# Running the first 128 prompt tokens through the trunk alone, and gathering their expert rows beside the rest

## The chip, the cores and the metric

The kernel runs on one core of a Trainium2 chip. The metric is the device time of one execution in microseconds (us), lower is better. All data are float32. TensorE (PE) multiplies, VectorE (DVE), ScalarE (ACT) and GpSimd (POOL) work on vectors, SyncE (SP) issues transfers, and sixteen DMA engines carry them.

## The reference, cut to what matters

One layer over 256 prompt tokens and 8 sample tokens (one new token for each of 8 sequences with 1024 cached keys), 264 columns in all. D_MODEL is 1024.

```
z, xbc, dt, q, k, v, iq, ik, iw, g_a, g_b = split(rms_norm(x) @ w_in)      # 81 tiles of 128 columns
xs, B, C   = silu(causal_conv(xbc))                                       # width 4
y_ssd      = chunked scan over 2 chunks of 128 tokens (state carried);  sample: one step of the recurrence
y_ssd      = grouped_rms_norm((y + d * xs) * silu(z))
y_att      = top-k sparse attention with a relative bias (prompt: 64 of <=256 keys; sample: 256 of 1025, paged)
x          = x + (sigmoid(g_a) * (y_ssd @ w_a) + sigmoid(g_b) * (y_att @ w_b)) @ w_out
h          = rms_norm(x)
# experts (PEER): 8 heads, two key sets of 128, 16 best of 16x16 sums, so 128 experts for a token
q          = h @ wq;  s = q . keys;  eidx, g = top16(s1 + s2), softmax
x          = x + sum over the 128 experts of  g * gelu(h . U[eidx]) * V[eidx]
```

The trunk (all up to h) is causal over the prompt: tokens 0 to 127 need nothing of tokens 128 to 255.

## The kernel before, in words

The work is a series of stages. Each is a block with one hand-written instruction list for each engine, semaphores between them, and a barrier of all engines at its end. Channels lie on partitions and the 264 tokens are columns, so a weight tile of 128x128 is loaded once and multiplied with 264 columns.

The stages in order: norm_in; project_attention (17 tiles of w_in); prepare_attention, choose_prompt and score_sample (indexer scores and the mask of the 64 keys); attend_prompt, with 32 steps (2 query blocks i of 128 tokens, 16 heads), between which 38 more tiles of w_in are multiplied (Projection.multiply, evacuate, convolve), and on DVE 32 rounds of max and match_replace that pick the sample's keys; time_steps; attend_sample, in which SP and POOL each issue half of the loads of 128 pages of K and V (128 KB each), SampleState updates 8 MB of recurrent state (loaded and stored), and LastGates multiplies the last 10 tiles; ssd_chunk 0 and 1; merge (w_a, w_b, w_out: 16 MB of weights, 256 products); peer_queries (wq: 8 MB, 128 products); peer.

peer handles three token tiles: 128 prompt tokens, 128 prompt tokens, and the 8 sample tokens with 16 rows of experts for each partition. Its work is 264 units (128 + 128 + 8). For a unit, POOL issues one indirect DMA that fetches for each of the 128 partitions one row of 2048 numbers of d_uv (U and V of one expert, 8 KB a row, 1 MB a unit) into one of RING = 8 slots (L1799); DVE takes the dot product with h (L1932); ACT makes gelu (L1746), the weight (L1749) and a 128x128 diagonal of the weights (L1752); PE multiplies that diagonal with the V half into acc (L1706: two products of 512 columns), which frees the slot for POOL. The experts are picked by choose() on DVE (L1831 to L1906), in five parts of 1, 2, 5, 8 and 8 heads, laid between the dots of the first tile by the table PACE. An order is nowhere computed: every engine does its list as written.

## Time and profile before

| | |
|---|---|
| median of 3 runs | 1549.29 us (1548.42 to 1551.8) |
| profiled execution | 1551.73 us |
| its span in the trace | 1550.1 us |
| busy: PE, DVE, ACT, POOL | 1265.0, 864.0, 608.0, 432.5 us |
| moved | 391.08 MB, mean 252 GB/s |

The span is divided into stages by the first and the last instruction of each. "DMA share" is the mean busy share of the sixteen DMA engines. A busy PE isn't a PE at its peak, since ends of products are modelled; what counts is how long a run of products takes from its first start to its last.

### The profile page before, as it was taken

What the parts mean: (1) busy time and instruction counts of PE and PEld (TensorE: products, weight loads), DVE (VectorE), ACT (ScalarE), POOL (GpSimd) and SP (SyncE); (2) the same over time, 40 slices, a digit from 0 to 9 for tenths busy, and PEclk for the clock granted to TensorE, in tenths of its full rate; (3) what the DMA queues carried; (4) which work ended last, traced back from release to release, by engine and by line L of the source; (5) the groups of instructions that cost most, each with busy time, mean ns of one, the idle gap of its engine ahead of it and who ended that gap; (6) DMA issues with size and microseconds to landing.
All of it is one profiled execution on the core that took longest, in us unless ns stands there. A gap on an engine that the chain in (4) does not pass through costs nothing. (4 is left out here: it accounts for less than half of the span.)

```text
span 1550.1 us, 18152 instructions
## 1 busy us (share of the span) xinstructions
PE 1265.0 (82%) x4972; PEld 768.5 (50%) x4972; DVE 864.0 (56%) x2312; ACT 608.0 (39%) x1556; POOL 432.5 (28%) x510
## 2 busy tenths in 40 slices
PE   5968999999677877699989678977976787878777
PEld 4846678777555555488878323322322322222222
DVE  1025459998192427650110798898995554544544
ACT  1125237878382414500001345443533444444443
POOL 1331002220121200000000354644787333333331
PEclk8978999999697988999999799999999999999999
DMA  4543223322387630144142799999996999999997
GB/s 157 171 156 99 80 82 122 110 96 93 129 311 288 207 106 1 67 173 169 55 158 87 313 421 400 421 421 409 397 421 284 419 422 423 421 422 422 422 422 317
DMA packets 77066, 391.08 MB, mean 252 GB/s; under 512 B 11384, under 2 KB 22168, under 8 KB 39616
## 3 DMA queue, kind: packets, MB, share of 16 engines
q0 software_dynamic: 43168, 287.34, 45.4%
q1 hardware_dynamic: 33088, 101.32, 18.8%
q10 hardware_dynamic: 736, 1.56, 0.3%
q8 instruction: 32, 0.52, 0.1%
q14 instruction: 42, 0.34, 0.1%
HBM read 378.43 MB, written 11.60 MB: 252 GB/s over the span
## 5 line engine op out<-in xcount | busy, mean ns | idle before, releaser
L1706 PE MATMUL pe_acc<-pe_uv,pe_dg 128*128 128x512 f32 (+1 forms) x1056 | 524.8, 624 | 147.5 <-ACT pe_dg L1752 143.9
L1932 DVE CUSTOM_DVE_ANT_0 pe_uv<-pe_uv,pe_hnat 128x1024 f32<-128x1024 f32 x264 | 321.4, 1219 | 195.5 <-DMA pe_uv<-d_uv,pe_idx 183.9
L1706 PEld LDWEIGHTS pe_acc<-pe_uv,pe_dg 128*128 128x128 f32 (+1 forms) x1056 | 180.1, 189 | 488.8 <-ACT pe_dg L1752 342.3
L1799 POOL DMA_INDIRECT pe_uv<-d_uv,pe_idx x256 | 319.1, 1246 | 337.4 <-PE pe_acc L1706 314.1
L180 PE MATMUL pi_ps<-xn,pi_w 128*128 128x264 f32 x944 | 226.6, 397 | 9.5 <-PEq L86 9.5
L180 PEld LDWEIGHTS pi_ps<-xn,pi_w 128*128 128x128 f32 x944 | 182.4, 197 | 42.2 <-issue 11.3
L1746 ACT ACTIVATE pe_gl<-pe_a 128x1 f32<-128x1 f32 x264 | 53.4, 202 | 351.4 <-DVE pe_a L1932 348.6
L1752 ACT ACTIVATE pe_dg<-cst,pe_w 128x128 f32<-128x128 f32 x256 | 102.8, 401 | 8.3
L1749 ACT ACTIVATE pe_w<-pe_gl,pe_gw 128x1 f32<-128x1 f32 x256 | 75.4, 295 | 31.5
L1781 POOL COPY pe_hrep<-hN 128x128 f32<-128x128 f32 x8 | 1.9, 295 | 298.0 <-POOLq L86 298.0
L1613 PE MATMUL pq_ps<-hN,pq_w 128*128 128x264 f32 x256 | 58.7, 393 | 5.7 <-DMA pq_w<-d_wq 5.7
L1498 PE MATMUL mg_pa<-Y,mg_w 128*128 128x264 f32 x256 | 58.4, 386 | 0.3 <-DVE Y L1557 0.3
L1613 PEld LDWEIGHTS pq_ps<-hN,pq_w 128*128 128x128 f32 x256 | 49.6, 194 | 14.8 <-DMA pq_w<-d_wq 6.1
L295 POOL DMA_DIRECT2D paged<-d_cik x64 | 34.3, 535 | 70.1 <-issue 70.1
L1498 PEld LDWEIGHTS mg_pa<-Y,mg_w 128*128 128x128 f32 x256 | 48.6, 190 | 8.9 <-DVE Y L1557 0.7
L225 DVE SCALAR_TENSOR_TENSOR pi_cv<-pi_raw,pi_cw,pi_cv 128x288 f32<-128x288 f32 x96 | 49.8, 519 | 3.4
L1190 DVE SCALAR_TENSOR_TENSOR ss_h<-ss_pb,ss_dtx,ss_h 128x128 f32<-128x128 f32 x128 | 35.0, 348 | 28.3 <-ACT ss_h L1177 19.1
L1544 ACT ACTIVATE mg_sq<-xT 128x264 f32<-128x264 f32 x8 | 3.4, 423 | 120.8 <-DVE xT L1571 120.8
L1831 DVE MAX8 pe_v<-pe_ps 128x8 f32<-128x128 f32 (+1 forms) x48 | 10.7, 283 | 70.1 <-PE pe_ps L1676 70.1
L243 POOL COPY pi_tail_p<-pi_raw 128x3 f32<-128x3 f32 x32 | 12.0, 375 | 132.0 <-ACT pi_raw L197 132.0
L448 DVE COPY pa_table<-pa_pt 16x384 f32<-16x384 f32 x1 | 0.5, 544 | 80.3 <-PE pa_pt L428 80.3
L275 PE MATMUL lg_ps<-xn,lg_w 128*128 128x264 f32 x160 | 41.4, 416 | 1.8 <-DMA lg_w<-d_w_in 1.3
(283 smaller groups left out, 1707.8 us busy)
## 6 DMA issues: line engine op xcount, KB each, us to landing
pi_w<-d_w_in SPq DMA_DIRECT2D x71, 512.0 KB, 3.3
mg_w<-d_w_ab SPq DMA_DIRECT2D x8, 1536.0 KB, 6.7
ss_h<-d_state SPq DMA_DIRECT2D x8, 1024.0 KB, 7.1
o_ssm_s<-ss_h SPq DMA_DIRECT2D x8, 1024.0 KB, 7.1
pq_w<-d_wq SPq DMA_DIRECT2D x16, 512.0 KB, 3.3
lg_w<-d_w_in SPq DMA_DIRECT2D x10, 512.0 KB, 6.1
paged<-d_ck POOLq DMA_DIRECT2D x32, 128.0 KB, 5.5
paged<-d_ck SPq DMA_DIRECT2D x32, 128.0 KB, 5.5
```

The costliest lines, as they stand in the source:

```text
L180: mm = pe.matmul(self.ps[:, n % BANKS, 0:T], self.w[:, n % WSLOTS, c * P:(c + 1) * P], self.k.xn[:, c, :], start=c == 0, stop=c == KD - 1)
L225: dve.scalar_tensor_tensor(out=cv, in0=self.raw[:, s, j:j + CV], scalar=self.cw[:, i, j:j + 1], in1=cv, op0=ALU.mult, op1=ALU.add).then_in ...
L275: mm = pe.matmul(self.ps[:, 0:T], self.w[:, s, c * P:(c + 1) * P], self.k.xn[:, c, :], start=c == 0, stop=c == KD - 1)
L1190: dve.scalar_tensor_tensor(out=h, in0=self.pb[:, i // 2, :], scalar=self.dtx[:, c, b:b + 1], in1=h, op0=ALU.mult, op1=ALU.add).then_inc(se ...
L1498: mm = pe.matmul(out[:, n % 2, 0:T], w[:, n % SLOTS, c * P:(c + 1) * P], rhs(c), start=c == columns[0], stop=c == columns[-1])
L1613: mm = pe.matmul(ps[:, n % WSLOTS, 0:T], w[:, n % WSLOTS, c * P:(c + 1) * P], k.hN[:, c, :], start=c == 0, stop=c == KD - 1)
L1706: mm = pe.matmul(acc[0:m, 4 * half:4 * half + 4, :], lhsT, uv[:, r, D_MODEL + half * 512:D_MODEL + (half + 1) * 512], start=False, stop=Fa ...
L1746: act.activation(gl[:, r:r + 1], a[:, r:r + 1], ACT.Gelu_apprx_tanh).then_inc(gelued, 1)
L1749: act.activation(wt[:, r:r + 1], gl[:, r:r + 1], ACT.Copy, scale=g).then_inc(weighed, 1)
L1752: act.activation(dg[:, r, :], k.ident, ACT.Copy, scale=wt[:, r:r + 1]).then_inc(diagonal, 1)
L1799: pool.indirect_dma_start(uv[:, r, :], None, k.d_uv[:], bass.IndirectOffsetOnAxis(ap=src, axis=0)).then_inc(gathered[r], 16)
L1932: dve.tensor_tensor_reduce(uv[:, r, 0:D_MODEL], uv[:, r, 0:D_MODEL], hnat[:, n, :], 1.0, 0.0, ALU.mult, ALU.add, a[:, r:r + 1]).then_inc(d ...
```

## The change

The prompt's two halves are separated. All w_in tiles are still multiplied over 264 columns at once, but their results are written into two sets of buffers (0: tokens 0 to 127; 1: tokens 128 to 255 and the sample). PARTS = ((0, 128), (128, 264)). The new order of stages is

norm_in, project_attention, prepare_attention, choose_prompt, score_sample, attend_prompt(0) with 44 tiles, time_steps with the last 6, ssd_chunk(0), merge(0) and queries(0) over 128 columns; then attend_prompt(1), attend_sample, ssd_chunk(1), merge(1), and queries(1) over 136 columns.

So w_a, w_b, w_out, wq and the keys are loaded twice, and the relative-bias tile (hankel) too. queries(0) picks the experts of head 0 for the first 128 tokens. From attend_prompt(1) on, every stage carries a list of pairs of units beside its own work: 12, 24, 7, 11 and 10 pairs, which are the 128 units of the first token tile. The other 68 pairs (128 units of the second tile and 8 of the sample) follow at the end of queries(1). A pair's dots stand in DVE's step m, its gelu, weights and diagonals in ACT's step m+1, its products in PE's step m+2 (`late`). The ring has 6 slots. The experts of the next head are picked between the dots of the current one: up to 7 of some 21 pieces behind each of the first pairs of 8. POOL issues gathers only; the page loads of attend_sample are all SP's. LastGates is gone.

```diff
         if n < XBC0:
-            act.activation(k.zs[:, n - Z0, :], ps, ACT.Silu).then_inc(self.evacuated, 1)
+            act.activation(k.zs[0][:, n - Z0, :], early, ACT.Silu)
+            act.activation(k.zs[1][:, n - Z0, :], late, ACT.Silu).then_inc(self.evacuated, 1)
...
+def late(at, m, lag):
+    return at[m - lag] if 0 <= m - lag < len(at) else []
...
-def attend_prompt(nc, k, tiles):
+def attend_prompt(nc, k, part, tiles, ex=None, pairs=()):
...
-        steps = [(i, j, half, r) for i in range(2) for j in range(2) for half in range(2) for r in range(REP)]
+        steps = [(part, j, half, r) for j in range(2) for half in range(2) for r in range(REP)]
+        at = shares(pairs, N)
+        rounds = range(SEL_S // 8) if part == 0 else ()
...
+            if part:
+                pe.wait_ge(hankel_loaded, 16)
...
+                for p in late(at, m, 2):
+                    ex.mix(pe, p)
...
+                for p in late(at, m, 0):
+                    ex.dots(dve, p)
...
+                for p in late(at, m, 1):
+                    ex.weigh(act, p)
...
-def attend_sample(nc, k):
+def attend_sample(nc, k, ex, todo):
...
+        when = shares(todo, 2 * PAGES + TS)
...
-            for i in (2 * half, 2 * half + 1):
+            for i in range(GP):
...
-            for visit in range(2 * VK):
-                load(pool, by_pool, 1, visit)
+            ex.gathers(pool, todo)
...
-def merge(nc, k):
+def merge(nc, k, part, ex=None, pairs=()):
+    (t0, t1), KB, SLOTS = PARTS[part], KI + KD, 3
...
+    at = shares(pairs, 2 * KD)
...
+class Experts:
+    RING, PAIRS = 6, 4
...
+    def gathers(self, pool, pairs):
+        end = min(2 * pairs[-1] + 2 + self.RING, self.UNITS) if pairs else self.RING
+        for u in range(self.sent, end):
+            n, i = self.tile(u)
+            if n < 2 and i % TOPK == 0:
+                pool.wait_ge(self.indexed, self.choice(u) + 1)
+            if n == 2 and i == 0:
+                pool.wait_ge(self.moved, 64)
+            if u >= self.RING:
+                pool.wait_ge(self.accumulated, u - self.RING + 1)
...
+    def dots(self, dve, p):
+        for u in (2 * p, 2 * p + 1):
...
+            dve.wait_ge(self.gathered[r], 16 * (u // self.RING + 1))
...
+            dve.tensor_tensor_reduce(self.uv[:, r, 0:D_MODEL], self.uv[:, r, 0:D_MODEL], h[:], 1.0, 0.0,
+                                     ALU.mult, ALU.add, self.a[:, p % self.PAIRS, u % 2:u % 2 + 1]
+                                     ).then_inc(self.dotted, 1)
+        c, j = self.choice(2 * p), p % 8
...
+            if j == 0:
+                self.choosing = self.choose(dve, follows)
+            if j < 4:
+                for _ in range(7):
+                    next(self.choosing, None)
...
+    def weigh(self, act, p):
+        c, q = self.choice(2 * p), p % self.PAIRS
+        act.wait_ge(self.dotted, 2 * p + 2)
+        act.activation(self.gl[:, q, :], self.a[:, q, :], ACT.Gelu_apprx_tanh).then_inc(self.gelued, 1)
...
+    def mix(self, pe, p):
+        for u in (2 * p, 2 * p + 1):
...
+            pe.wait_ge(self.diagonal, u + 1)
...
+            for half in range(2):
+                mm = pe.matmul(self.acc[0:m, half, :], self.dg[:, r, 0:m],
+                               self.uv[:, r, D_MODEL + half * 512:D_MODEL + (half + 1) * 512],
+                               start=False, stop=False, skip_group_check=True)
+            mm.then_inc(self.accumulated, 1)
...
+    ends = [0, 12, 36, 43, 54, 64]
+    pairs = [list(range(a, b)) for a, b in zip(ends, ends[1:])]
...
+                    attend(nc, k, prompt)
+                    ex = Experts(nc, last, k)
+                    queries(nc, k, ex, 0, [])
...
+                    attend_prompt(nc, k, 1, [], ex, pairs[0])
+                attend_sample(nc, k, ex, pairs[1])
...
+            ssd_chunk(nc, k, 1, ex, pairs[2])
+            merge(nc, k, 1, ex, pairs[3])
...
+            queries(nc, k, ex, 1, pairs[4])
```

ACT's list in the attention of the second query block before: between the exp of one head (L787) and the next stand the tiles of the projection, here gates (L200) and a convolved tile (L204).

```order
L787 ACT_TABLE_LOAD
L787 ACTIVATE ap_p,ap_st<-ap_l,ap_st 128x256
L795 ACTIVATE ap_pt<-ap_pst 128x256
L801 ACTIVATE yatt<-ap_pso 64x128
L200 ACT_TABLE_LOAD
L200 ACTIVATE gate<-pi_ps 128x264
L204 ACT_TABLE_LOAD
L204 ACTIVATE xbc<-pi_cv 128x288
```

The same place now, in attend_prompt(1): L778 is the exp, L1723 the gelu of a pair, L1733 its two weights and L1739 its two diagonals.

```order
L778 ACT_TABLE_LOAD
L778 ACTIVATE ap1_p,ap1_st<-ap1_l,ap1_st 128x256
L786 ACTIVATE ap1_pt<-ap1_pst 128x256
L792 ACTIVATE yatt1<-ap1_pso 64x128
L1723 ACT_TABLE_LOAD
L1723 ACTIVATE pe_gl<-pe_a 128x2
L1733 ACTIVATE pe_w<-pe_gl,pe_gw 128x1 x2
L1739 ACTIVATE pe_dg<-cst,pe_w 128x128 x2
```

The projection's tiles have left this place, and a pair with a table load of its own stands in 12 of the 16 steps.

PE's list of one page visit in the first part of attend_sample before: transposes of the pages (L1331), logits (L1316), and two spreads for the state (L1167).

```order
L1331 MATMUL as_tr<-cst,paged 128x128 x8
L1316 MATMUL as_pl<-as_kt,as_qd 32x128 x8
L1167 MATMUL ss_pb<-cst,xbc 128x128 x4
L1167 MATMUL ss_pc<-cst,xbc 128x128 x4
L1331 MATMUL as_tr<-cst,paged 128x128 x8
```

The same visit now, with the four products of a pair (L1761) behind it.

```order
L1341 MATMUL as_tr<-cst,as_kv 128x128 x8
L1326 MATMUL as_pl<-as_kt,as_qd 32x128 x8
L1188 MATMUL ss_pb<-cst,xbc1 128x128 x4
L1188 MATMUL ss_pc<-cst,xbc1 128x128 x4
L1761 MATMUL pe_acc<-pe_uv,pe_dg 128x512 x4
L1341 MATMUL as_tr<-cst,as_kv 128x128 x8
```

The transposes of the next visit stand behind the pair's products, which wait for the pair's diagonals.

## Rows read from the trace of the kernel before

**Rows 1.** The page's 40 equal slices of the span, GB/s in each.

```profile
GB/s 157 171 156 99 80 82 122 110 96 93 129 311 288 207 106 1 67 173 169 55 158 87 313 421 400 421 421 409 397 421 284 419 422 423 421 422 422 422 422 317
```

**Rows 2.** Windows by stage: length, busy time (x instructions) by engine, PEclk, DMA share, GB/s.

```profile
199.00:392.00 193.00, 188.40 (x880) 149.90 (x880) 165.53 (x385) 139.06 (x290) 32.12 (x96) 0.98 0.31 101
392.00:412.00 20.00, 15.60 (x68) 13.57 (x68) 3.74 (x15) 7.54 (x13) 0.00 (x0) 0.76 0.19 57
412.00:566.00 154.00, 114.02 (x873) 82.34 (x873) 70.70 (x421) 64.44 (x179) 34.37 (x64) 0.85 0.73 254
566.00:607.00 41.00, 29.86 (x201) 22.64 (x201) 27.71 (x56) 16.74 (x45) 0.00 (x0) 0.84 0.01 1
607.00:653.00 46.00, 36.30 (x264) 27.90 (x264) 29.44 (x66) 23.27 (x60) 0.00 (x0) 0.92 0.06 24
653.00:784.00 131.00, 121.19 (x528) 101.82 (x528) 34.06 (x56) 8.49 (x18) 0.00 (x0) 0.96 0.34 129
784.00:848.00 64.00, 58.72 (x256) 49.62 (x256) 5.13 (x9) 6.26 (x16) 0.00 (x0) 0.95 0.43 148
848.00:1150.00 302.00, 236.68 (x576) 93.60 (x576) 272.06 (x860) 125.99 (x357) 166.06 (x125) 0.97 0.96 394
1150.00:1200.00 50.00, 33.15 (x64) 11.74 (x64) 34.81 (x50) 16.69 (x50) 38.04 (x17) 0.93 0.77 314
1200.00:1520.00 320.00, 255.01 (x529) 88.82 (x528) 159.24 (x262) 137.84 (x403) 122.51 (x128) 1.00 1.01 422
```

**Rows 3.** Chain of work: start, length, what; unbroken runs of products.

```profile
957.65 14.00 PE pe_acc L1706 x32
1077.10 3.61 PE pe_ps L1676 x32
```

**Rows 4.** Line L1498, the products of merge: ns min/median/max, first and last start.

```profile
L1498 PE MATMUL mg_pa<-Y,mg_w x256: 386/386/490, 669.7 to 748.3; 128*128 128x264 f32 x128
L1498 PE MATMUL mg_pb<-yatt,mg_w x128: 386/386/810, 659.8 to 741.2; 128*128 128x264 f32 x128
```

**Rows 5.** Timeline of one unit in the second tile: start, length, engine, line.

```profile
1300.05 1.23 DVE L1932 CUSTOM_DVE_ANT_0 pe_uv<-pe_uv,pe_hnat 128x1024 f32<-128x1024 f32 x1 [1.24 <-DMA pe_uv<-d_uv,pe_idx]
1301.32 0.20 ACT L1746 ACTIVATE pe_gl<-pe_a 128x1 f32<-128x1 f32 x1 [1.42 <-DVE pe_a L1932]
1301.97 0.40 ACT L1752 ACTIVATE pe_dg<-cst,pe_w 128x128 f32<-128x128 f32 x1
1302.43 1.98 PE L1706 MATMUL pe_acc<-pe_uv,pe_dg 128*128 128x512 f32 x4 [0.49 <-ACT pe_dg L1752]
1304.68 0.94 POOL L1799 DMA_INDIRECT pe_uv<-d_uv,pe_idx  x1 [1.54 <-PE pe_acc L1706]
```

**Rows 6.** Windows inside attend_sample (K, softmax, V), and the first choice of experts.

```profile
420.00:492.00 72.00, 48.41 (x512) 37.28 (x511) 45.60 (x288) 45.85 (x128) 18.48 (x35) 0.86 0.93 336
492.00:510.00 18.00, 13.00 (x43) 9.48 (x42) 2.91 (x8) 3.68 (x8) 0.00 (x0) 0.78 0.22 79
510.00:566.00 56.00, 47.80 (x313) 32.86 (x311) 19.75 (x107) 14.91 (x44) 12.89 (x24) 0.92 0.65 216
850.80:859.40 8.60, 6.37 (x44) 5.90 (x44) 7.95 (x33) 2.91 (x3) 0.00 (x0) 0.82 0.01 3
```

**Rows 7.** DMA issues: tile, engine, count, KB each, us to landing.

```profile
hankel<-s_table SPq DMA_DIRECT2D x1, 2048.0 KB, 8.6
```

**Rows 8.** Groups by line in 199 to 392 us: the exp of a second-block step.

```profile
L787 ACT ACTIVATE ap_p<-ap_l,ap_st 128x256 f32<-128x256 f32 x16 | 8.1, 508 | 6.0 <-DVE ap_st L755 5.9
```

**Rows 9.** Line L1799, the gathers, from issue to landing.

```profile
DMA to landing us min/median/max: 5.5/15.1/24.5
```

**Rows 10.** Timeline of POOL, 1140 to 1200 us: one issue of a gather.

```profile
1155.60 19.98 POOL L1799 DMA_INDIRECT pe_uv<-d_uv,pe_idx  x1 [1.35 <-PE pe_acc L1706]
```

**Rows 11.** Timeline of ACT around a change of its table.

```profile
859.58 1.28 ACT L1729 ACT_TABLE_LOAD   x1
860.87 0.22 ACT L1729 ACTIVATE pe_gw<-pe_gw 128x16 f32<-128x16 f32 x1
```

More of the change, by code:

```diff
@@ L897, in _ @@
         def _(pe):
-            for n in tiles:
+            for n in tiles[:3]:
                 k.proj.multiply(pe, n)
@@ L1108, in _ @@
                                   ALU.mult).then_inc(mixed, 1)
+                for p in late(at, g, 0):
+                    ex.dots(dve, p)
             finish(GROUPS - 1)
             dve.wait_ge(y_out, GROUPS)
+        if ex:
+            @block.gpsimd
+            def _(pool):
+                ex.gathers(pool, pairs)
         if c:
@@ L1373, in _ @@
                     ssd.spread(pe, EARLY + b)
-                for g in after[VK + 1 + b]:
-                    gates.multiply(pe, g)
+                for p in late(when, 2 * PAGES + b, 2):
+                    ex.mix(pe, p)
+            for m in (0, 1):
+                for p in late(when, 2 * PAGES + TS + m, 2):
+                    ex.mix(pe, p)
             pe.wait_ge(out, 4)
@@ L1390, in _ @@
                     ssd.fade(act, n // 2)
-            for g in after[VK]:
-                gates.evacuate(act, g)
+                if n % 2 == 1:
+                    for p in late(when, n // 2, 1):
+                        ex.weigh(act, p)
             act.wait_ge(negated, 1)
@@ L1406, in _ @@
                     ssd.fade(act, EARLY + b)
-                for g in after[VK + 1 + b]:
-                    gates.evacuate(act, g)
+                for p in late(when, 2 * PAGES + b, 1):
+                    ex.weigh(act, p)
+            for p in late(when, 2 * PAGES + TS, 1):
+                ex.weigh(act, p)
         @block.vector
@@ L1438, in _ @@
             dve.tensor_scalar(pd[:], k.own_h, pr[:, PAST:NKS], None, ALU.mult).then_inc(newed, 1)
-            for u in range(EARLY, ssd.UNITS):
-                ssd.update(dve, u)
+            for b in range(TS):
+                if EARLY + b < ssd.UNITS:
+                    ssd.update(dve, EARLY + b)
+                for p in late(when, 2 * PAGES + b, 0):
+                    ex.dots(dve, p)
             ssd.finish(dve)
@@ L1572, in _ @@
+                for p in late(at, KD + n, 0):
+                    ex.dots(dve, p)
             dve.wait_ge(added, KD)
[L1575 to L1584 removed]
+        if ex:
+            @block.gpsimd
+            def _(pool):
+                ex.gathers(pool, pairs)
@@ new lines, in _ @@
+        @block.gpsimd
+        def _(pool):
+            if last:
+                pool.memset(wide[:], 0.0).then_inc(cleared, 1)
+                for c in range(KD):
+                    pool.wait_ge(normed, c + 1)
+                    pool.tensor_copy(hrep[:, c, :].rearrange("p (r b) -> p r b", b=TS),
+                                     hN[:, c, P:W].unsqueeze(1).broadcast_to([P, P // TS, TS])).then_inc(repeated, 1)
+                ex.gathers(pool, rest)
+            else:
+                ex.gathers(pool, pairs)
@@ new lines, in _ @@
+            if not last:
+                for _ in ex.choose(dve, 0):
+                    pass
+                ex.weights(dve, 0)
+                return
+            start = None
+            for n in range(NT):
+                for p in late(at, n, 0):
+                    ex.dots(dve, p)
+                if n == 4:
+                    start = ex.choose(dve, first)
+                if 4 <= n < NT - 2:
+                    for _ in range(4):
+                        next(start, None)
+                if n == NT - 3:
+                    for _ in start:
+                        pass
+                if n == NT - 1:
+                    ex.weights(dve, first)
@@ L1978, in attend @@
             score_sample(nc, k)
-            attend_prompt(nc, k, part[2])
-        time_steps(nc, k, part[3])
-    attend_sample(nc, k)
+            attend_prompt(nc, k, 0, part[2])
+            time_steps(nc, k, part[3])
+        k.Y[0], k.rms[0] = tensors(nc, early, "right", Y0=(P, KI, P), rms0=(P, GROUPS, P))
+        ssd_chunk(nc, k, 0)
+        merge(nc, k, 0)
 def build(nc, ins, outs):
```

988 lines of the change are left out of this document (495 added, 493 removed).

## The prediction

> **What bounds the kernel now.** I read the slices first, then the windows by stage, then the chain of waits and single units. The slices show two kernels in one [rows 1]: up to the 22nd slice (about 850 us) the DMA engines move 1 to 311 GB/s, and from then on about 420. The windows name the stages [rows 2]. In the trunk PE is the busiest engine (188 of 193 us in the attention with the projection, 121 of 131 in merge, 59 of 64 in the queries). In the experts DMA is: share 0.96 while experts are still chosen and 1.01 from 1200 to 1520 us, when PE is busy for 255 of 320 us and DVE for 159. A unit is 1.05 MB, at the 422 GB/s of that stretch 2.49 us. 264 x 2.49 = 657 us of transfer are made after 848 us, though the engines' idle time lies before. That is what the change wants to use. What speaks against a full gain: a unit also costs PE 14.0/8 = 1.75 us [rows 3], and in the trunk PE is busy already.
>
> **Prices.** A product of 128x128 weights with 264 columns: 192 of them (384 records) from 659.8 to 748.3 us, so 0.461 us, 3.69 us for a tile of 8 [rows 4]. With 128 columns: 3.61/16 = 0.226 us [rows 3]. The price goes by columns, so splitting 264 into 128 and 136 costs PE almost nothing in the products; it costs the weights a second time (16 MB, 9 MB) and each stage's own start and end. A unit: dot 1.23 us; on ACT 1.05 from the start of the gelu (1301.32) to the end of the diagonal (1301.97 + 0.40) [rows 5], some 1.6 for a pair, whose gelu is one; products 1.75. A choice of one head: 8.6 us of DVE [rows 6].
>
> **Until the first gathers** (spans of before are the windows):
> - to 199 us: one added copy, 0 us.
> - attend_prompt(0). 38 tiles are 140 of the 193 us, which leaves 53 us for 32 steps; a second-block step has twice the columns, so 16 first-block steps are a third, 18 us. Now 44 x 3.69 = 162, plus 18, plus 4 for filling: 184 us. The 32 rounds of the sample's keys stay on DVE, which was busy 165 of 193 us before and has fewer steps beside them now, so PE covers them.
> - time_steps: 20 us with 2 tiles. Three tiles precede the chain and three stand behind its last products, where nothing covers them: 20 + 11 + 1 = 32 us.
> - ssd_chunk(0): 41 us, plus squares and sums of the norm behind the last group: 44.
> - merge(0): 256 x 0.226 = 58 us, and what merge had beside its products: 131 - 256 x 0.461 = 13, now 15 with the weights at 16 MB in 58 us (276 GB/s, which the slices show reached [rows 1]): 73.
> - queries(0): 128 x 0.226 = 29, 6 for the start, 5 for the scores and turned h, 2 for a barrier: 42. The choice of head 0 (8.6 us) hides beside it.
> Sum 199 + 184 + 32 + 44 + 73 + 42 = 574 us. Before, 848 us stood here with all of the trunk done.
>
> **The stages with pairs.** First without pairs. attend_prompt(1): PE waits for the bias tile, 8.6 us to land [rows 7], then 16 double steps of 2.2 us, with the latencies of their chain 3: 9 + 48, less 7 for overlap at the ends, 50. attend_sample without the ten gate tiles (37 us of PE, of which I take half off the span because the page loads were the other limit, share 0.93 in its first part [rows 6]): 135. ssd_chunk(1): 46 + 2. merge(1): 256 x 0.240 + 14 = 75. queries(1): 31 + 19 with the sample's scores: 50. Together 358, so the divided trunk alone would end at 932, 84 us later than before: that is the fixed price.
>
> Now 64 pairs. Bounds for a pair: below, 0 us would be full hiding, but PE alone needs 3.5 us and is busy 114 of 154, 36 of 46, 121 of 131 and 59 of 64 us in these stages, so at least some 3 us shows; above, a pair that hides nothing costs its transfer, 4.97 us, or with dots, gelu and products in sequence more. I go through the stages. attend_prompt(1), 12 pairs: PE 35 + 42, ACT some 1.3 us a step of its own (an estimate from the exp's 0.51 [rows 8] and two copies), 21, 12 x 1.6 for pairs and 25 table loads of 1.28 = 32 more (exp and gelu alternate), together 72, DVE some 1.2 a step, 19, with 30 for dots and 2 choices of 8.6 = 66, transfers 60: four nearly equal lists in lockstep, 95 us. attend_sample, 24 pairs: transfers 0.73 x 154 = 112, less 5 MB of gates (12), plus 48 x 2.49 = 119: at least 219 us by DMA; the middle 18 us (share 0.22) can only fill the ring; 232. ssd_chunk(1), 7 pairs: a chain of PE, ACT and DVE, and exp against gelu again; 48 + 7 x 3.7 = 74. merge(1), 11 pairs: PE 61 + 39 and 15: 115 (transfers 39 MB, 93 us, fit under it). queries(1), 10 pairs: PE 31 + 35 and 16: 82. Sum 598 us, so 240 us for 64 pairs, 3.75 us a pair. These stages end at 574 + 598 = 1172 us.
>
> **The rest.** 136 units follow, 6 of them already in the ring: 130 x 2.49 = 324. The last unit's way through DVE, ACT and PE takes 4.4 us [rows 5] and the output's copy and store some 4; 10 with pairs. Between the tiles the sample's scores and h are formed and acc is handed over: 8. The ring of 6 in pairs: from landing to the next issue of a slot one unit took 4.6 us (1300.05 to 1304.68 [rows 5]); with the second unit of the pair to wait for, some 7.4. A ring turns in 6 x 2.49 = 14.9 us, which leaves 7.5 for a landing, and a free one takes 5.5 [rows 9]. So DMA stays the bound with 2 us to spare. A pair with 7 pieces of a choice takes DVE 2.5 + 2.9 + gaps = 5.6 us against 4.97, three in a row lose 2 us, just the spare. I add 10 us for the eight choices: 352. In return POOL's long issues should go: one gather took 19.98 us to issue while DVE ran without a break on 2.2 us operations [rows 10], and the DMA share fell to 0.77 [rows 2]; the choices are now in pieces of 256 elements.
> The Trainium skill (SBUF — State Buffer, section SBUF: two separate sides) says that GpSimd, which writes the descriptors of its own transfers, is locked out of a port while VectorE holds it, and the transfer waits. The slow issue agrees. Its section Who interferes with whom adds that an operation with two SBUF inputs contends with a GpSimd read; the dot is one, and dots now stand in the trunk's stages too. No row shows how much that costs there; the sum has nothing for it.
> Of ACT: a table load takes 1.28 us and the next ACTIVATE follows at once, 859.58 to 860.87 [rows 11]. The Trainium skill (ScalarE: Activation LUTs, What ACT_TABLE_LOAD costs) adds a drain and comes to some 2.66 us a switch. By that, as an estimate, attend_prompt(1) would be bound by ACT and 20 us longer, ssd_chunk(1) 15. The row shows no such gap, and the sum goes by the row.
>
> **Sum.** 1172 + 352 = 1524 us of span. The profiled execution was 1.6 us longer than its span and 2.4 over the median of the runs, so 1523 to 1526; I say **1525 us**, 1.6% faster.
>
> **Rivals.**
> 1. Slower: a pair in the trunk costs its whole 4.97 us. For it: all engines' lists are in order, PE's transposes of the next page visit stand behind the pair's products, and these behind ACT's diagonals, so the longest of three lists sets each step and DVE, busy 45.6 us in 12 visits with an update [rows 6], would have 3.8 + 2.5 for the dots + 1.1 for choices = 7.4 us a visit of the longest page part. Against it: PE and ACT are idle for a third to a half in attend_sample. 932 + 64 x 4.97 + 352 = 1602. The point from which it decides is 1550.1 - 932 - 352 = 266 us, 4.16 us a pair; my 3.75 is only 10% below.
> 2. Faster: every stage with pairs runs at its longest engine: 77, 219, 62, 102, 72 = 532, and the rest in 345: 1451. For it: the ring carries 15 us of transfers over each barrier. Against it: the first three have three engines within 10% of each other and steps of uneven length.
> 3. The ring starves: choices and the pair's latency eat more than the 2 us of spare, and a unit in the rest takes 2.75 instead of 2.49 us: 130 x 0.26 = 34 us more, 1559, slower. Against it: before, the gathers kept 0.96 to 1.01 with DVE nearly always busy, but with 8 slots and single units.
> 4. It doesn't do what it says: the first gathers come late, since the choice of head 0 waits for something, and only half of the pairs find data ready. The lists show no such wait; 30 us more, 1555. (The rivals' times are sums made as the forecast's 1524; what lies around the span moves them by under 2 us.)
>
> **How the numbers follow.** Forecast and its surroundings 0.44; rival 1 0.22; rival 2 0.15; rival 3 0.14; rival 4 0.05. A measurement of this kernel tells 0.2% (3 us) from no change. Faster: 0.40 of the forecast's, all of rival 2, and 0.04 of 3 and 4: 0.59. Within 3 us: 0.05. Slower 0.36. The forecast's own range, with 5% on each stage with pairs, is 1490 to 1550. The range for 8 of 10 cuts the ends of rivals 1 and 2: 1465 to 1605.
>
> **What would show it.** The first gather at about 550 us; the stages at 574, 669, 901, 975, 1090 and 1172; 420 GB/s after that with 2.5 us a unit and no issue of POOL over 5 us; ACT_TABLE_LOAD about 1.28 us. If the last 136 units start after 1198 us the kernel is slower for rival 1's reason, if they start before and the end is late, for rival 3's. The prediction is wrong if the part before the first gathers isn't within 15 us of 574, or PE's price doesn't go by columns.

## The result and the profile after

The changed kernel takes 1604.11 us (median of 4 runs, 1600.05 to 1609.34), the kernel before beside it 1550.55 us: ratio 1.035, 95% interval 1.031 to 1.038. It is 3.5% slower; the forecast was 1525 us, 1.6% faster. The profiled execution has a span of 1601.4 us, 77 more than the 1524 of the sum.

The lines of the page after that answer to [rows 1], each number one of 40 slices of 40 us: the transfers now begin at about 560 us instead of 850, but the slices with pairs move 157 to 382 GB/s, and those after them 385 to 411, not 420.

```profile
span 1601.4 us, 19044 instructions
...
PE   5968899998869858858786658599599777767676
...
DMA  4543234444036685879999946788898999999996
GB/s 154 166 129 101 66 116 130 129 135 137 1 119 237 212 301 183 306 264 364 382 375 333 370 157 224 289 345 317 321 374 321 385 391 393 393 411 396 390 397 243
```

The windows by stage, to be read beside [rows 2]: busy time of each engine, granted clock, DMA share, GB/s.

```profile
core 0: us, PE busy (x) PEld busy (x) DVE busy (x) ACT busy (x) POOL busy (x), PEclk, DMA share, GB/s
200.00:383.50 183.50, 178.55 (x816) 147.91 (x816) 151.85 (x305) 98.00 (x254) 23.95 (x96) 0.98 0.42 129
383.50:424.00 40.50, 35.38 (x133) 29.77 (x134) 3.74 (x15) 10.77 (x24) 0.00 (x0) 0.75 0.18 54
424.00:466.00 42.00, 31.85 (x216) 24.68 (x216) 23.21 (x48) 20.84 (x61) 0.00 (x0) 0.88 0.00 1
466.00:539.50 73.50, 62.85 (x528) 61.60 (x528) 20.57 (x57) 6.60 (x18) 0.00 (x0) 0.93 0.62 229
539.50:590.80 51.30, 36.71 (x296) 35.22 (x296) 12.58 (x50) 9.94 (x27) 5.72 (x6) 0.93 0.83 308
590.80:700.50 109.70, 81.36 (x272) 43.30 (x272) 61.39 (x208) 63.05 (x148) 25.06 (x24) 0.88 0.69 249
700.50:944.30 243.80, 171.62 (x905) 88.62 (x906) 155.02 (x640) 98.54 (x298) 50.09 (x48) 0.81 0.91 346
944.30:1026.40 82.10, 61.70 (x336) 40.77 (x336) 58.23 (x141) 47.86 (x111) 14.99 (x14) 0.87 0.53 192
1026.40:1146.80 120.40, 102.23 (x616) 80.28 (x616) 55.64 (x142) 26.92 (x80) 23.62 (x23) 0.93 0.85 332
1146.80:1231.00 84.20, 75.96 (x415) 55.43 (x416) 47.05 (x126) 25.77 (x81) 24.28 (x29) 0.95 0.93 352
1231.00:1601.00 370.00, 267.06 (x579) 102.76 (x577) 227.70 (x569) 111.07 (x367) 150.11 (x130) 0.96 0.94 374
```

The stages that the forecast had at 184, 44 and 73 us take 184, 42 and 73.5. The others are each too long: the start of attend_prompt(1) is at 590.8 us (forecast 574), then 109.7 (95), 243.8 (232), 82.1 (74), 120.4 (115), 84.2 (82), and 370 for the rest (352). Together 17 + 15 + 12 + 8 + 5 + 2 + 18 = 77 us. No single stage holds the miss, so the question is what all of them share.

One row stands out only when the end of a stage is looked at. The timeline of the changed kernel at the end of attend_sample, where "idle before <-releaser" stands in brackets:

```profile
start us, us, engine line op out<-in xcount [idle before <-releaser]
930.26 0.60 PE L1394 MATMUL as_tr<-cst,as_p 128*128 128x128 f32 x4
...
930.70 0.94 POOL L1686 DMA_INDIRECT pe_uv<-d_uv,pe_idx  x1 [0.78 <-PE pe_acc L1761]
930.90 0.93 DVE L1478 COPY yatt<-as_tr 64x32 f32<-64x32 f32 x4 [5.46 <-PE as_tr L1394]
944.28 0.93 PEld L945 LDWEIGHTS sc_tr<-cst,xbc 128*128 128x128 f32 x5 [13.66 <-issue]
944.32 0.23 DVE L1076 COPY Y<-ys 128x128 f32<-128x128 f32 x1 [12.48 <-PEq L88]
```

From 931.8 to 944.3 us no engine works. L88 is the barrier that closes every stage. POOL has gathers in flight, and the GB/s row of the DMA view shows what happens to them (the 20 us from 926 in 40 slices): they land by about 940, and then nothing moves, since no slot comes free before the next stage runs.

```profile
GB/s 426 361 393 442 393 426 197 246 295 410 311 328 377 426 410 410 442 410 442 410 442 410 442 410 459 410 377 213 66 0 0 0 0 0 0 0 0 0 0 0
```

The same at 691.1 to 700.3 us, 1019.0 to 1026.4 us and 1137.3 to 1146.8 us. Before, no gather was ever in flight over a stage's end.

### The profile page after: what moved, and what is told of

Its sections match the earlier page's. It is cut to its first block and busy times, and to the rows that moved or that the text cites. A ratio compares the mean times of both kernels' runs of the same rounds, so it can differ in the third digit from the quotient of the medians.

```text
span 1601.4 us, 19044 instructions
## 1 busy us (share of the span) xinstructions
PE 1261.5 (79%) x5788; PEld 832.3 (52%) x5788; DVE 867.7 (54%) x2415; ACT 571.9 (36%) x1577; POOL 354.6 (22%) x447
## 3 DMA queue, kind: packets, MB, share of 16 engines
q10 hardware_dynamic: 736, 1.56, 0.3%
## 5 line engine op out<-in xcount | busy, mean ns | idle before, releaser
L1761 PE MATMUL pe_acc<-pe_uv,pe_dg 128*128 128x512 f32 (+1 forms) x1056 | 508.2, 628 | 110.3 <-ACT pe_dg L1739 110.3
L1686 POOL DMA_INDIRECT pe_uv<-d_uv,pe_idx x256 | 281.3, 1099 | 919.2 <-PE pe_acc L1761 686.8
L1761 PEld LDWEIGHTS pe_acc<-pe_uv,pe_dg 128*128 128x128 f32 (+1 forms) x1056 | 197.9, 197 | 379.5 <-issue 213.6
L183 PE MATMUL pi_ps<-xn,pi_w 128*128 128x264 f32 x1104 | 264.4, 400 | 12.7 <-PEq L88 12.3
L183 PEld LDWEIGHTS pi_ps<-xn,pi_w 128*128 128x128 f32 x1104 | 216.7, 198 | 53.4 <-issue 14.9
L1723 ACT ACTIVATE pe_gl<-pe_a 128x2 f32<-128x2 f32 x132 | 26.9, 203 | 355.6 <-DVE pe_a L1702 355.3
L1937 PE MATMUL pq_ps<-pq_hN,pq_w 128*128 128x128 f32 (+1 forms) x512 | 66.3, 287 | 30.4 <-DMA pq_w<-d_wq 30.4
L1739 ACT ACTIVATE pe_dg<-cst,pe_w 128x128 f32<-128x128 f32 x256 | 87.3, 388 | 0.0
L1937 PEld LDWEIGHTS pq_ps<-pq_hN,pq_w 128*128 128x128 f32 x512 | 63.9, 199 | 36.4 <-DMA pq_w<-d_wq 32.1
L1733 ACT ACTIVATE pe_w<-pe_gl,pe_gw 128x1 f32<-128x1 f32 x256 | 61.9, 289 | 5.4 <-ACT pe_gl L1723 0.4
L1524 PE MATMUL mg_pa<-Y,mg_w 128*128 128x128 f32 (+1 forms) x512 | 60.5, 277 | 0.0
L1524 PE MATMUL mg_pb<-yatt,mg_w 128*128 128x128 f32 (+1 forms) x256 | 36.5, 302 | 24.4 <-DMA mg_w<-d_w_ab 24.3
L1198 ACT ACTIVATE ss_h<-ss_h,ex 128x128 f32<-128x128 f32 x128 | 39.2, 393 | 32.5 <-DMA ss_h<-d_state 32.5
L1524 PEld LDWEIGHTS mg_pb<-yatt,mg_w 128*128 128x128 f32 x256 | 34.9, 213 | 27.8 <-DMA mg_w<-d_w_ab 25.9
L1723 ACT ACT_TABLE_LOAD x35 | 44.9, 1283 | 0.6
## 6 DMA issues: line engine op xcount, KB each, us to landing
as_kv<-d_ck SPq DMA_DIRECT2D x64, 128.0 KB, 13.4
```

The costliest lines, as they stand in the source:

```text
L183: mm = pe.matmul(self.ps[:, n % BANKS, 0:T], self.w[:, n % WSLOTS, c * P:(c + 1) * P], self.k.xn[:, c, :], start=c == 0, stop=c == KD - 1)
L1198: act.activation(h, h, ACT.Copy, scale=k.ex[:, c, TS + b:TS + b + 1]).then_inc(self.faded, 1)
L1524: mm = pe.matmul(out[:, n % 2, 0:W], w[:, n % SLOTS, c * P:(c + 1) * P], rhs(c), start=c == columns[0], stop=c == columns[-1])
L1686: pool.indirect_dma_start(self.uv[:, u % self.RING, :], None, self.k.d_uv[:], bass.IndirectOffsetOnAxis(ap=src, axis=0)).then_inc(self.gat ...
L1723: act.activation(self.gl[:, q, :], self.a[:, q, :], ACT.Gelu_apprx_tanh).then_inc(self.gelued, 1)
L1733: act.activation(self.wt[:, q, j:j + 1], self.gl[:, q, j:j + 1], ACT.Copy, scale=g).then_inc(self.weighed, 1)
```

## The experiments

Fourteen kernels ran. Each is the changed kernel with the edit shown, unless said otherwise; a stage's time is read between the first instructions of it and of the next. Lines left out of an edit are marked with dots.

**1. No pairs in the trunk.** The lists of pairs are empty, all 132 stand at the end. The second tile's scores get a buffer of their own, and the choice of its first head moves from queries(1) into the rest (both left out of the cut below).

```diff
-    ends = [0, 12, 36, 43, 54, 64]
-    pairs = [list(range(a, b)) for a, b in zip(ends, ends[1:])]
+    pairs = [[] for _ in range(5)]
...
-        rest = range(pairs[-1] + 1, ex.UNITS // 2) if last else ()
+        rest = range(0, ex.UNITS // 2) if last else ()
```

> The trunk is divided as in the changed kernel, but no pair stands in it: the first six gathers are still sent in queries(0), all 132 pairs follow queries(1), and tile 1's scores have a buffer of their own. The forecast had the rest start at 932 us here. Theory A (the pairs are what cost more than 3.75 us each, the division is priced right): start of the rest at 940 to 955 us (932 and the 16 us that the part before the first gathers was too short, if nothing else), so a pair in the trunk costs (1231 - 947) / 64 = 4.4 us. Theory B (the division itself is dearer than thought, the pair is priced right): start at 975 to 995, a pair 3.75 to 4.0 us. In the rest 258 units follow; at 2.72 us a unit, as the changed kernel's rest shows, 702 us and some 30 for the ends: 1665 to 1690 in all; at the 2.49 us of the kernel before 1605 to 1630.

Measured 1703.22 us, ratio 1.097 (1.093 to 1.101). The stages of its trunk (windows as above):

```profile
589.70:651.90 62.20, 52.07 (x160) 33.91 (x160) 16.49 (x81) 18.07 (x64) 0.00 (x0) 0.59 0.11 35
651.90:822.00 170.10, 86.66 (x713) 54.48 (x714) 70.94 (x421) 58.01 (x167) 0.00 (x0) 0.66 0.61 199
822.00:872.50 50.50, 36.47 (x280) 28.63 (x280) 33.47 (x73) 20.77 (x60) 0.00 (x0) 0.87 0.06 22
872.50:948.10 75.60, 64.71 (x528) 63.62 (x528) 21.25 (x56) 6.68 (x18) 0.00 (x0) 0.92 0.61 223
```

The rest starts at 995 us (the products that open acc, at 994.6; in the changed kernel at 1231.1), not at 932: theory B. From the start of attend_prompt(1) that is 404.9 us here and 640.3 there, so a pair costs 235.4 / 64 = 3.68 us. The forecast said 3.75. What was too low is the trunk without pairs, 405 us where the sum had 358. The largest part is attend_sample, 170 us for 135; PE waits there, as the waits of this kernel from 652 to 822 us say:

```profile
engine line waited for: us in total, times, longest us
PE as_pl L1377 <- DMA as_kv<-d_cv: 39.5, 13, 4.5
PE as_tr L1341 <- DMA as_kv<-d_ck: 14.9, 7, 3.9
```

and the transfers are small (its V part moved 109 to 121 GB/s in most of its slices).

The granted clock has a part too. In attend_prompt(1) PE first waits 9.3 us for the bias tile; the next 32 us it is busy without a break at a granted clock of 0.50, the lower of its two levels (1.2 GHz). The first row is a window, the others the starts of single steps:

```profile
597.60:630.00 32.40, 32.39 (x85) 20.39 (x85) 9.67 (x48) 9.11 (x33) 0.00 (x0) 0.50 0.00 1
```

```profile
608.52 1.22 PE L698 MATMUL ap_psl<-att 64*128 64x256 f32 x2
612.10 1.22 PE L698 MATMUL ap_psl<-att 64*128 64x256 f32 x2
...
643.21 0.70 PE L698 MATMUL ap_psl<-att 64*128 64x256 f32 x2
645.13 0.70 PE L698 MATMUL ap_psl<-att 64*128 64x256 f32 x2
```

A step takes 3.58 us at the lower level and 1.92 at the higher; the forecast had 2.2. In the changed kernel, where the pairs' products stand between the steps, this stage has a granted clock of 0.88 instead of 0.59, and attend_sample 0.81 instead of 0.66. So taking the pairs away also took clock away: the price of 3.68 us is a net one, less what the higher clock gives back to the steps beside the pairs; how much that is wasn't measured.

**2. Engine work without transfers.** Units 6 to 127 aren't gathered; the engines work on what the slots hold.

```diff
+            if self.RING <= u < self.PER:
+                continue
             src = self.idx[:, n, i:i + 1] if n < 2 else self.idxq[:, i:i + 1]
```

> Units 6 to 127 are not gathered; their dots, gelus and products run on what the ring's slots already hold, so all engine work is there and 122 of 264 transfers are left out. Theory T (the transfers, by their volume and by slowing the weight and page loads, make a pair dear): the stages from attend_prompt(1) to queries(1) fall from 640 us to some 510 to 560, attend_sample from 234 to 175, merge(1) and queries(1) little. Theory E (the in-order lists of engines make it dear): they stay above 600 us, attend_prompt(1) within 5 us of 108 and attend_sample above 215.

**3. Transfers with little engine work.**

```diff
-            dve.tensor_tensor_reduce(self.uv[:, r, 0:D_MODEL], self.uv[:, r, 0:D_MODEL], h[:], 1.0, 0.0,
+            d = 16 if u < self.PER else D_MODEL
+            dve.tensor_tensor_reduce(self.uv[:, r, 0:d], self.uv[:, r, 0:d], h[:, 0:d], 1.0, 0.0,
...
-                mm = pe.matmul(self.acc[0:m, half, :], self.dg[:, r, 0:m],
+                mm = pe.matmul(self.acc[0:m, half, 0:d], self.dg[:, r, 0:m],
```

> All transfers and all waits stay, but the dot of a unit of the first tile runs over 16 columns instead of 1024 and its products over 16 columns instead of 512 each, so DVE's and PE's share of a pair nearly goes (ACT's stays). Theory T: attend_sample stays within 10 us of 234, merge(1) and queries(1) fall by at most 15 us each, the whole gets 20 to 50 us faster. Theory E: the stages fall by 64 x 2.5 us or more, 120 us and over, attend_sample to the 219 us of its transfers at 422 GB/s or below, merge(1) from 112 to 75 to 93, queries(1) from 94 to 60.

Measured 1535.36 us (ratio 0.989, 0.985 to 0.993) without the transfers and 1563.25 us (1.008, 1.005 to 1.010) with the light units. By stage, in us (queries(1) up to the products that open the second tile's acc):

| stage | no pairs | no transfers | light units | changed kernel |
|---|---|---|---|---|
| attend_prompt(1), 12 pairs | 62.2 | 101.2 | 97.0 | 109.7 |
| attend_sample, 24 | 170.1 | 199.0 | 249.8 | 243.8 |
| ssd_chunk(1), 7 | 50.5 | 75.9 | 76.1 | 82.1 |
| merge(1), 11 | 75.6 | 111.3 | 108.5 | 120.4 |
| queries(1), 10 | 46.5 | 87.7 | 77.0 | 84.3 |

In sum 575 and 608 us of 640. Without transfers neither theory's numbers are met (510 to 560, and above 600). With light units theory T's are: 41 us faster, attend_sample 6 us longer, merge(1) 12 and queries(1) 7 shorter. But the light units also lower the granted clock, to 0.60, 0.57, 0.70, 0.85 and 0.84 in the five stages (changed kernel: 0.88, 0.81, 0.87, 0.93, 0.96), so what DVE's and PE's work costs is underrated by this run; without transfers the clock stays (0.88, 0.89, 0.89, 0.95, 0.92). attend_sample gets 45 us shorter without the gathers, so transfers hold much of it. In the other four, 73 to 109% of what the pairs cost stays when either half is taken away, 80 to 109% in the run whose clock stays. That fits steps that are chains over three engines, in which a pair costs its way through them; the chain by itself wasn't measured.

**4. One table on ACT.** The gelu of the first tile's pairs is a plain copy.

```diff
-        act.activation(self.gl[:, q, :], self.a[:, q, :], ACT.Gelu_apprx_tanh).then_inc(self.gelued, 1)
+        act.activation(self.gl[:, q, :], self.a[:, q, :], ACT.Gelu_apprx_tanh if p >= self.PER // 2 else ACT.Copy).then_inc(self.gelued, 1)
```

> The gelu of the first tile's pairs is a plain copy, which needs no table of its own, so the 35 table loads between exp and gelu go (45 us of ACT). Theory 'tables' (ACT's list sets the steps of attend_prompt(1) and ssd_chunk(1)): attend_prompt(1) from 108 to about 90, ssd_chunk(1) from 92 to about 76, attend_sample and the others the same, 25 to 40 us faster in all. Rival (ACT waits anyway in these stages and the loads fill its idle time): less than 8 us.

Measured 1600.5 us (1.032, 1.026 to 1.039): no difference that can be told. L1723's table loads went from 35 to 9 and those at the exp from 25 to 15,

```profile
L1723 ACT ACT_TABLE_LOAD x9 | 11.5, 1283 | 0.2
L778 ACT ACT_TABLE_LOAD x15 | 19.2, 1283 | 4.5 <-PEq L88 4.3
```

so at least 36 x 1.28 = 46 us of ACT's time, and attend_prompt(1) got 6 us shorter, ssd_chunk(1) none. The loads lay in ACT's idle time, so this run can't price a switch. The Trainium skill (ScalarE: Activation LUTs, What ACT_TABLE_LOAD costs) gives a load 1283 ns and adds a drain that makes a switch some 2.66 us. Every load here takes 1283 ns, and no row shows such a drain (the next ACTIVATE follows at once, [rows 11]).

**5. A deeper ring in the rest.** Ten slots instead of six from unit 134 on; the buffers for a pair's dots and gelus are six instead of four, which the expectation leaves out.

```diff
-    RING, PAIRS = 6, 4
+    RING, PAIRS, MORE = 6, 6, 4
...
+            if u < self.PER + self.RING:
+                r = u % self.RING
+            else:
+                r = min(range(self.RING + self.MORE), key=lambda x: last.get(x, -1))
```

> The changed kernel with four more ring slots (10 instead of 6) from unit 134 on, when the trunk's memory is free; nothing else differs. Theory R (the ring of 6 is what makes a unit of the rest take 2.72 us instead of 2.49): landings go from 8.8 us to some 15, the rest moves 415 to 422 GB/s instead of 389 to 400, and the last 128 units take 2.49 us: 25 to 33 us faster than the 1604 us, 1571 to 1579. Rival (the choices between the pairs or the pairs' order set the pace): less than 8 us.

Measured 1590.1 us (1.025, 1.023 to 1.027), 14 us faster; the profile has 356.5 us from the last query product to the last store instead of 378.2. From 1240 us on, the changed kernel first and then the deeper ring:

```profile
1240.00:1360.00 120.00, 91.10 (x178) 35.74 (x176) 71.86 (x173) 35.15 (x114) 48.17 (x45) 0.90 0.98 390
1360.00:1480.00 120.00, 86.06 (x184) 33.65 (x184) 82.43 (x216) 37.70 (x124) 55.30 (x46) 0.99 1.00 400
```

```profile
1240.00:1360.00 120.00, 91.79 (x201) 36.27 (x201) 82.02 (x209) 40.12 (x136) 54.25 (x51) 1.00 1.01 421
1360.00:1480.00 120.00, 91.72 (x192) 35.60 (x192) 83.64 (x214) 37.65 (x125) 54.78 (x48) 0.97 1.01 421
```

Theory R holds in its rate, 421 GB/s (a landing there takes 17.9 us, median, instead of 8.8), but the whole gains 14 us where 25 to 33 were expected. The rest itself is 21.7 us shorter; POOL stood 17.2 us ahead of the last 8 units, whose indices come late, while the ring drained (8.9 us in the changed kernel), and the stages before the rest took 8 us more in this execution (648.3 for 640.3); the cause of that stays open. A DMA share of 0.98 was no proof that the transfers ran at their rate.

**6. Half of the page loads on POOL again, without pairs.** The edit to the kernel of experiment 1:

```diff
+        by_pool = [sem(f"lpool{s}") for s in range(NG)]
...
-        def load(eng, visit):
+        def load(eng, loaded, half, visit):
...
-            for i in range(GP):
+            for i in (2 * half, 2 * half + 1):
...
+            for visit in range(NG):
+                load(pool, by_pool, 1, visit)
```

> The divided trunk without pairs (as in the run without pairs, 1703 us), but POOL issues half of attend_sample's page loads as in the kernel before. Theory Q (SP alone issues 128 page loads at about 1.05 us each, and that sets the stage): attend_sample and what follows to the copy of ys (170 us in the run without pairs) fall to 135 to 145 us, the loads of d_cv from 110-119 GB/s to 200 and over, the whole to 1668 to 1680. Rival C (the lower granted clock, 0.52 to 0.78 in this stage, or the missing gate tiles set it): 160 us or more, the whole above 1692.

Measured 1662.38 us (1.067, 1.064 to 1.069), 41 us faster than without the split. attend_sample:

```profile
660.20:784.80 124.60, 75.24 (x714) 46.40 (x714) 70.41 (x422) 57.70 (x167) 34.42 (x64) 0.79 0.79 272
```

45 us shorter, more than theory Q expected, and 10 below the forecast's 135. PE's waits for pages fall from 54.4 to 22.4 us. Rival C, the clock, isn't the cause but has a part: it rose from 0.66 to 0.79 with the shorter waits. SP's own list in the changed kernel says why the stage was long; 16 page loads take 17.89 us, 1.12 each, so 128 take 143 us:

```profile
875.98 17.89 SPq L1283 DMA_DIRECT2D as_kv<-d_cv  x16
893.92 0.43 SPq L1172 DMA_DIRECT2D o_ssm_s<-ss_h  x1
895.11 3.71 SPq L1283 DMA_DIRECT2D as_kv<-d_cv  x4
```

Without pairs (experiment 1) the price is the same, and SP issues V's loads from 736.5 to 811.6 us with only three stores between them:

```profile
741.91 35.90 SPq L1283 DMA_DIRECT2D as_kv<-d_cv  x32
```

**7 and 8. The same split with pairs, alone and with the deeper ring.** POOL's list takes the page loads and the gathers of a step together (the rest of the edit is as in experiment 6):

```diff
-            ex.gathers(pool, todo)
+            for m, some in enumerate(when):
+                for visit in ((m,) if m < VK else (2 * m - VK, 2 * m - VK + 1)):
+                    if visit + NG < 2 * VK:
+                        load(pool, by_pool, 1, visit + NG)
+                if some:
+                    ex.gathers(pool, some)
```

> The changed kernel with half of attend_sample's page loads on POOL, between the gathers of its pairs. Theory Q: attend_sample was held by SP's issues with pairs too, at 234 us for 48 gathers and 128 pages; it falls to the 219 us of its transfers, 12 to 20 us faster in all (1584 to 1592). Rival T (the transfers set the stage once 24 pairs are in it): within 5 us of 1604. Rival P (POOL's page loads now queue behind gathers that wait for a free slot): slower by 5 to 20 us.

> Both edits together. If they are independent: the sum of their gains, by theories Q and R 1604 - 16 - 29 = 1559 us, still above the 1550 us of the kernel before, since the divided trunk's price stays. If Q fails with pairs: as the deeper ring alone, about 1575.

Measured 1655.44 us (1.069, 1.066 to 1.071) and 1632.36 us (1.053, 1.051 to 1.055). Rival P, at 51 us where I had put 5 to 20: from the first load of V to the next stage 182.5 us instead of 123.6. POOL waits 131.5 us for the products (36 times, 19.7 at the longest), and the page loads behind it are issued too late:

```profile
POOL pe_uv L1695 <- PE pe_acc L1770: 131.5, 36, 19.7
...
PE as_pl L1386 <- DMA as_kv<-d_cv: 44.6, 5, 9.6
```

A gather of step m waits for products that PE runs in step m+2, behind visits whose pages stand behind that gather. The deeper ring is worth 23 us here; both expected times for the two edits together, 1559 and 1575 us, are missed, since the split lost.

**9. The gathers two steps later in POOL's list.** The edit to the kernel of experiment 7:

```diff
-                if some:
-                    ex.gathers(pool, some)
+                for n in late(when, m, 2):
+                    ex.gathers(pool, [n])
```

> As the run with half of the page loads on POOL, but the gathers of a step stand two steps later in POOL's list, where the products that free their slots stand on PE; the page loads no longer queue behind a gather that waits for them. Theory P (the order in POOL's list, not the split, cost the 59 us of the V part): attend_sample and what follows to the copy of ys fall from 292 us to 219 to 230 (244 in the changed kernel), the whole to 1580 to 1592 us. Rival (POOL can't issue page loads beside gathers without loss, because of its descriptors): above 1604.

Measured 1601.28 us (1.031, 1.029 to 1.033). Theory P is right that the order cost the 54 us between 1655.44 and 1601.28, and its forecast of a gain over the changed kernel is a miss: the stage takes 237.9 us instead of 243.8, the whole 3 us less, which can't be told from nothing. With 24 pairs in it, attend_sample has a DMA share of 0.91 (354 GB/s here, 346 in the changed kernel), whoever issues the pages, and 15.1 us of it are the idle end. That its transfers hold the rest of it fits experiment 2 and isn't shown by itself:

```profile
698.40:936.30 237.90, 165.21 (x906) 84.75 (x906) 154.71 (x641) 97.78 (x298) 86.18 (x112) 0.84 0.91 354
```

So the pairs there cost 237.9 - 124.6 = 113 us, 4.7 each, once the stage beside them isn't slowed. The 3.1 us that they seemed to cost (243.8 - 170.1 = 73.7 over 24) was the price beside a stage that SP's issues had made long.

**10. The edits of experiments 5 and 9, the bias tile in four parts and more weight slots.**

```diff
-                sp.dma_start(k.hankel[1][:], hankel).then_inc(hankel_loaded, 16)
+                for a in range(0, HEADS, 4):
+                    sp.dma_start(k.hankel[1][:, a:a + 4, :], hankel[:, a:a + 4, :]).then_inc(hankel_loaded[a // 4], 16)
...
+    WS = 8 if part else WSLOTS
```

> The same with the ring of 10 in the rest, the bias tile of attend_prompt(1) loaded in four parts with a wait each, and eight slots instead of four for the query weights of queries(1). Sum of the single gains: 1604 - 18 (page loads) - 18 (ring) - 6 (bias tile: 9.6 us of wait, a quarter of it stays) - 8 (a part of the 30 us that PE waits for query weights) = 1554 us, level with the kernel before. If the waits for weights in queries(1) come from the shared queues and not from too few slots, that part stays and it is 1562.

Measured 1572.49 us (1.015, 1.013 to 1.016), 18 above the sum: the page loads gave 3 and not 18, the wait for the bias tile fell from 9.6 to 5.6 us, that for query weights in queries(1) from 16.2 to 15.1. Against experiment 9 the three other edits gave 28.8 us, of which the ring is 23 by experiments 7 and 8.

**11. The kernel before, page loads on SP alone.**

```diff
+                load(sp, by_pool, 1, visit)
-            for visit in range(2 * VK):
-                load(pool, by_pool, 1, visit)
```

> The kernel before with all 128 page loads of attend_sample issued by SP and none by POOL, nothing else. Theory Q: its attend_sample goes from 154 us to 170 to 185 and the whole from 1550 to 1566 to 1581. Rival (gate tiles on PE and the transfers hide the issues there): below 1555.

Measured 1587.34 us (1.024, 1.022 to 1.025): 36 us for this part of the change alone, a little over the range of theory Q.

**12 and 13. Ends of stages that don't wait for POOL's gathers**, with the pairs and without them.

```diff
     def close():
+        if KEPT is not None and prefix != "pe_":
+            KEPT.extend(made)
+            nc.all_engine_barrier(sem_only=True)
+            return
-        nc.clear_and_free_semaphores(made)
+        nc.clear_and_free_semaphores(made + (KEPT or []))
         nc.all_engine_barrier()
...
-        block = ctx.enter_context(nc.Block())
+        block = ctx.enter_context(nc.Block(no_gpsimd_drain=KEPT is not None))
```

> The changed kernel; from queries(0) on a stage ends in a barrier of semaphores alone, without the drain of POOL and without clearing the stage's semaphores (they are cleared once at the end). Theory W (a stage's end waits until the gathers in flight have landed: in the changed kernel no engine works from 691.1 to 700.3, from 931.8 to 944.3 and from 1137.3 to 1146.8 us, and the DMA engines fall idle too): each of the four ends with gathers in flight gets 7 to 11 us shorter, the barrier itself staying at some 2 us, and the ring goes on filling; 30 to 42 us faster, 1562 to 1574. Rival (the idle time is the gathers' bandwidth, which is only moved: the stages after it then wait for their data instead): less than 12 us.

> The same edit on the divided trunk without pairs, where only the end of queries(0) has gathers in flight. Theory W: 4 to 10 us faster than the 1703 us (five plain barriers get a little cheaper), so the price of a pair in the trunk falls by some 0.5 us against the run without pairs. Rival: as much as in the run with pairs.

Measured 1580.56 us (1.017, 1.015 to 1.020), 24 us faster, and without pairs 1698.41 us (1.095, 1.091 to 1.098) against 1703.22, 5 us that the intervals don't part from nothing. The end of attend_sample in the first of them:

```profile
924.14 0.93 DVE L1485 COPY yatt<-as_tr 64x32 f32<-64x32 f32 x4 [1.25 <-PE as_tr L1401]
926.38 0.85 PEld L952 LDWEIGHTS sc_tr<-cst,xbc 128*128 128x128 f32 x8 [2.52 <-issue]
926.42 0.23 DVE L1083 COPY Y<-ys 128x128 f32<-128x128 f32 x1 [1.35 <-PEq L92]
```

1.35 us instead of 12.48. That the gathers in flight make the wait, and not the drain and the clearing as such, the kernel of experiment 1 shows: with the same full ends of stages and no gather in flight, that place takes 1.56 us.

```profile
822.03 0.23 DVE L1076 COPY Y<-ys 128x128 f32<-128x128 f32 x1 [1.56 <-PEq L88]
```

Theory W is right in its mechanism, and too high in its size: of the idle 7 to 12 us at an end the stages get back 6.6 (attend_prompt(1)), 12.7, 3.2 and 5.6 us (merge(1)), and queries(1) is 6.2 longer (90.5 for 84.3). The part that stays is the rival's, it seems: the small loads at the start of the next stages land later (as_rel after 7.1 us instead of 2.5). Experiment 13 was to have the end of queries(0) with gathers in flight; in the changed kernel they had landed before it, and that end takes about 1 us.

**14. All edits together.** Experiment 10 with the ends of 12.

> The version with split page loads, ring of 10 in the rest, bias tile in four parts and eight weight slots (1572 us), with the same ends of stages. By theory W 1572 - 30 to 40 = 1532 to 1542 us, faster than the 1551 us of the kernel before, ratio 0.988 to 0.994; by the rival 1560 or more.

Measured 1544.31 us (1540.16 to 1556.03, 12 runs), ratio 0.997, interval 0.994 to 0.999: 5 us faster than the kernel before by the ratio, 8 by the medians, just past what can be told from no change, and above the expected 1532 to 1542. Its rest begins at 1190.3 us instead of 1231.1 and runs at 421 and 420 GB/s.

## Why the prediction was wrong, step by step

- **Until the first gathers, 574 us; measured 590.8.** The attention, the first ssd_chunk and merge came within 2 us, so PE's price does go by columns. time_steps took 40.5 for 32: its six tiles took 27.4 us, 4.6 each where the sum had 3.69, at a granted clock of 0.79 and 0.80 in the two runs of three. queries(0) took 51.3 for 42: PE waited 14.3 us for query weights. I read this from the trace and didn't test it. The prediction's own mark, within 15 us of 574, is missed by 2.
- **"Together 358, so the divided trunk alone would end at 932, 84 us later than before: that is the fixed price." This step failed.** Without pairs it takes 405 us and the rest starts at 995. Within it the term "attend_sample without the ten gate tiles ... 135" is the worst, 170 us. It counted what left PE and nothing of what came to SP: 64 page loads moved from POOL to SP's list, at 1.1 us each. Undoing that gives 45 us back without pairs, and doing it alone to the kernel before costs 36. I had written that the page loads were all SP's and hadn't multiplied. The next is attend_prompt(1), 62 us for 50: most of its steps ran at the lower clock, 3.58 us each where the sum had 2.2. The same stage took 57.2, 62.2 and 67.3 us in experiments 13, 1 and 6, which have the same instructions there, at a granted clock of 0.64, 0.59 and 0.52. The sum had no term for the clock.
- **"240 us for 64 pairs, 3.75 us a pair."** Measured 3.68, right in the sum by luck: attend_sample's pairs were cheap (3.1) beside a stage that SP's issues had made long, those of attend_prompt(1) (4.0), ssd_chunk(1) (4.5) and merge(1) (4.1) dearer. With the page loads split, the kernels with and without pairs (experiments 9 and 6) take 642.9 and 365.5 us for these stages, 4.33 us a pair (4.5 with attend_prompt(1) as short as in experiment 13): past the 4.16 from which rival 1 decides.
- **A wait that no step had.** A stage's end with gathers in flight waits for their landing. Rival 2 even spoke for itself with "the ring carries 15 us of transfers over each barrier"; the barrier held them. Its measured price is 24 us (experiment 12), some 19 of it due to the pairs by the run without them. It is inside the 3.68 us; without it a pair costs (618.4 - 400.2) / 64 = 3.41, by experiments 12 and 13.
- **The rest, 352; measured 370.** Rival 3 was right beside the main miss, in a smaller size: 120 gathers are issued from 1239.3 to 1556.4 us, 2.66 us a unit where it said 2.75 and the forecast 2.49 (the 2.72 in the expectations is 370 us over 136 units, with the ends in it), worth 14 to 22 us by the deeper ring.
- **Tables and POOL's issues.** ACT_TABLE_LOAD is 1.28 us and no issue of POOL is over 2.6 us, as forecast; removing at least 36 of the loads gives nothing that can be told.
- **Rivals.** The rest starts at 1231 us, past the 1198 that I had set as the mark of rival 1. But a pair costs 3.68 us, not 4.97; the mark didn't separate a dear pair from a dear trunk, and by itself would have given the wrong cause. Only the run without pairs told them apart.

By size: 17 us before attend_prompt(1), 47 in the trunk without pairs, 18 in the rest, less 5 for the pairs (235 for 240): 77 us.

What stays open: time_steps' and queries(0)'s 18 us were not tested, nor what a pair would cost at an equal clock, and what sets attend_sample once the page loads are split. POOL's drain and the clearing of semaphores were taken away together, so which of the two waits isn't told.

## What to carry to other kernels

When a change moves instructions that issue transfers, multiply their number by the queue's time for one, and do so for the queue that gets them, not only for the engine that loses its work. When a ring of transfers is to run on over a barrier, look in the trace at an end of a stage with a transfer in flight, or take it that it is waited for. And price a background load by taking it away: only then is the stage's own cost apart from it. Read the granted clock in both runs, since the load may be what keeps it up, and mistrust a cheap price: it may be the shadow of another wait.

## What the runs showed of the hardware

- A dynamic page load takes SP 1.12 us (16 in 17.89 with gathers beside it, 32 in 35.90 without), though its DMA instruction is recorded at 0.34.
- A stage's end with gathers in flight took 7.4 to 12.5 us in the changed kernel; 1.6 with the same end and none in flight, and 1.4 with them and a semaphore barrier alone.
- PE busy without a break for 32 us at a granted clock of 0.50, after a wait of 9.3 us (experiment 1): a step of attention then took 3.58 us, at the higher level 1.92.
- A DMA share of 0.98 to 1.00 came with 390 and 400 GB/s at 6 slots, and of 1.01 with 421 at 10 slots (the kernel before had 422 with 8, [rows 2]).
- With gathers beside it, a page load of K landed after 13.4 us (median), without pairs after 2.9; a query tile's 0.5 MB after 7.9 us (both passes), in the kernel before after 3.3.
